# Feed-forward output of a hybrid decoder block: block products spread among plain units, last addend put into PSUM

### What does this kernel compute?

```python
D_MODEL, SEQ, FFN_HIDDEN = 2048, 256, 5632

def rms_norm(x, gain):
    xf = x.astype(jnp.float32)
    y = xf * lax.rsqrt(jnp.mean(xf * xf, axis=-1, keepdims=True) + RMS_EPS)
    return (y * gain.astype(jnp.float32)).astype(x.dtype)

    ...
    h = rms_norm(x, ffn_pre_gain[l])
    gt, up = jnp.split(h @ w_ffn_in[l], 2, axis=-1)
    x = x + rms_norm((jax.nn.silu(gt) * up) @ w_ffn_out[l], ffn_post_gain[l])
```

### What was edited?

The output stage gets its own step order. `out_segment` lists the plain units of both column chunks of a pair alternately, and `spread` lays the products among them one at a time (P1, P5, P6, P2, P7, P3, P4 of each group). The number of groups stays three in the first pair and four in the second, so the steps stay 53 and 56. Three raw slots are added for blocks and units of this stage. For the last pair, VectorE adds the fourth chunk's addend into its PSUM banks, and TensorE's last four units accumulate on it; the square, and the product with the gain, then read PSUM, the second after the first. In segment 2 of the feed-forward input, two pieces of VectorE work (`x_sums_lo(1)`, `hidden_turn(1)`) move to later steps.

```diff
-SLOTS = RING + EARLY_SLOTS + GROUP_SLOTS
+OUT_SLOTS = 3
+SLOTS = RING + EARLY_SLOTS + GROUP_SLOTS + OUT_SLOTS
+OUT_GROUPS = ((0, 1, 2), (0, 1, 2, 3))
...
+def out_segment(m):
+    groups = range(len(OUT_GROUPS[m]), 11)
+    plain = [(f"n{n}", UK * g + k) for g in groups[:-2] for n in range(2) for k in range(UK)]
+    plain += [(f"n{n}", UK * groups[-2] + k) for n in range(2) for k in range(2 * UK)]
+    products = [(kind, g) for g in OUT_GROUPS[m] for kind in ("P1", "P5", "P6", "P2", "P7", "P3", "P4")]
+    return spread(plain, products, len(plain) - 4 - 4 * m, 6 - 2 * m)
+
+def spread(plain, products, n, lead):
     order, done = [], 0
     for k, product in enumerate(products):
-        upto = LEAD + (k + 1) * (len(plain) - LEAD) // (len(products) + 1)
+        upto = lead + (k + 1) * (n - lead) // (len(products) + 1)
         order += plain[done:upto] + [product]
         done = upto
     return order + plain[done:]
...
+        if first[key] >= s_fo + 8 and last[key] < half:
+            slots += range(SLOTS - OUT_SLOTS + (last[key] >= outs[0].last["P1"]), SLOTS)
...
-                    if i > 1 and v == b.first + 1:
-                        if i == 2:
-                            x_sums_lo(1)
+                    if i == 2 and v == b.first + 3:
+                        x_sums_lo(1)
+                    if i > 1 and v == b.first + (5 if i == 2 else 1):
                         hidden_turn(i - 1)
...
+                    if m == 1 and v == b.last["P4"] + 2:
+                        dve.wait_ge(u_done, 2)
+                        dve.wait_ge(unit_used, b.last["P4"] + 1)
+                        for h in range(HALVES):
+                            v_.tensor_tensor(bank(1, h), bank(1, h), y3_part_of(3, h), ALU.add).then_inc(last_seeded, 1)
...
             for h in range(HALVES):
-                if h == 0:
-                    dve.wait_ge(acc0_full, G_FI + 4)
-                else:
-                    dve.wait_ge(unit_used, S_END)
-                v_.tensor_tensor(last_sum[:, h], bank(1, h), y3_part_of(3, h), ALU.add).then_inc(acc_taken[h], 1)
-                dve.wait_ge(acc_taken[h], G_FO + 4)
-                own.link(v_.tensor_tensor(yg3[:, h, 3 * NC:], last_sum[:, h], post_gain3[:, 3 * NC:], ALU.mult))
+                dve.wait_ge(squared, 41 + h)
+                own.link(v_.tensor_tensor(yg3[:, h, 3 * NC:], bank(1, h), post_gain3[:, 3 * NC:], ALU.mult))
                 dve.wait_ge(y3_std, h + 1)
                 own.link(v_.reciprocal(rstd[:, N_Y3, h:h + 1], rstd[:, N_Y3, h:h + 1]))
...
-            out_plain(0, 6, 0, 3, (G_FO, G_FO))
-            pe.wait_ge(up_taken, 22)
-            out_plain(6, 6, 1, 3, (G_FO, G_FO))
-            out_pair(12, 0, 0)
...
+            for m, b in enumerate(OUTS):
+                for v, (kind, g) in enumerate(b.order[:-4] if m else b.order, b.first):
...
+                    if kind == "n0":
...
+                        late_unit(v, [bank(0, h) for h in range(HALVES)], g, begin, hT_hi, hT_lo)
...
+                    if kind == "P5":
+                        pe.wait_ge(hs_lo, g + 1)
+                        late_product(v, side[:, 3], *sum_of(H_hi[g], H_lo[g], 0), begin)
...
+            pe.wait_ge(last_seeded, 2)
```

More of the change, by code:

```diff
@@ L78, in __init__ @@
     def __init__(self, i, first, order):
-        self.i, self.p, self.first, self.order = i, PAIRS[i], first, order
+        self.i, self.p, self.first, self.order = i, PAIRS[i] if i < 11 else 0, first, order
         self.end = first + len(order)
+        self.last = {kind: first + n for n, (kind, _) in enumerate(order)}
+        if i > 10:
+            return
         self.gates_end = first + sum(kind != "up" for kind, _ in order[:order.index(("up", 2 * PAIRS[i - 1] if i > 1 else 4))])
-        self.last = {kind: first + n for n, (kind, _) in enumerate(order)}
 def segment(i):
@@ L90, in segment @@
     products = [(kind, g) for kind in ("P1", "P5", "P6", "P2", "P7", "P3", "P4") for g in range(PAIRS[i] if i < 11 else 0)]
+    return spread(plain, products, len(plain), LEAD)
+def out_segment(m):
[5 more added lines that the diff above has]
+def spread(plain, products, n, lead):
     order, done = [], 0
     for k, product in enumerate(products):
-        upto = LEAD + (k + 1) * (len(plain) - LEAD) // (len(products) + 1)
+        upto = lead + (k + 1) * (n - lead) // (len(products) + 1)
         order += plain[done:upto] + [product]
@@ L105, in now @@
         return S_FI + len(steps)
-    for i in range(1, 12):
-        order = segment(i)
-        if i < 11:
+    for i in range(1, 14):
+        order = segment(i) if i < 12 else out_segment(i - 12)
+        if i != 11:
             bodies.append(Body(i, now(), order))
+        else:
+            s_fo = now() + len(order)
         at = {what: now() + n for n, what in enumerate(order)}
@@ L114, in late_units @@
                 steps.append([(kind, i - 1, g), 0, []])
+                continue
+            if kind in ("n0", "n1"):
+                steps.append([("out", 2 * (i - 12) + int(kind[1]), g), 0, []])
                 continue
@@ L127, in late_units @@
                 wanted.append((max(at["P6", g] + 1, v - 2), b11, b21, b11, at["P6", g] + 1, v))
[L128 to L155, removed]
     for number, (v, dst, minuend, subtrahend, splits, product) in enumerate(sorted(wanted, key=lambda w: w[0]), 1):
@@ L164, in late_units @@
             last[k] = S_FI + n
-    free = [S_FI - RING + 1 + k for k in range(RING)] + [0] * (SLOTS - RING)
+    outs = bodies[10:]
+    half = outs[1].last["P4"]
+    free = [S_FI - RING + 1 + k for k in range(RING)] + [0] * (SLOTS - RING - OUT_SLOTS) + [s_fo + 1] * OUT_SLOTS
     rounds = [S_FI // RING] * RING + [0] * (SLOTS - RING)
@@ L172, in late_units @@
         if bodies[1].first + 2 * RING <= first[key] and last[key] < bodies[7].end:
-            slots += range(RING + EARLY_SLOTS, SLOTS)
+            slots += range(RING + EARLY_SLOTS, SLOTS - OUT_SLOTS)
+        if first[key] >= s_fo + 8 and last[key] < half:
+            slots += range(SLOTS - OUT_SLOTS + (last[key] >= outs[0].last["P1"]), SLOTS)
         slot = min(slots, key=lambda k: free[k])
@@ L182, in late_units @@
         plan[S_FI + n] = place[key] + (t, [tuple(place[k] for k in a[:3]) + a[3:] for a in sums])
-    return loads, plan, bodies, s_fo, now()
-LATE_LOADS, LATE_STEPS, BODIES, S_FO, S_END = late_units()
+    return loads, plan, bodies[:10], outs, half, s_fo, now()
+LATE_LOADS, LATE_STEPS, BODIES, OUTS, HALF, S_FO, S_END = late_units()
 COUNT = [sum(p > 0 for p in PAIRS[:i + 1]) for i in range(11)]
@@ L243, in trunk @@
         raw = at("raw", 0, [RING, UK, NC])
-        late_raw = [raw[:, k] for k in range(RING)] + [at(f"raw{kb}", kb, [UK, NC])[:] for kb in (112, 116, 156, 160, 104, 148)]
+        late_raw = [raw[:, k] for k in range(RING)] + [at(f"raw{kb}", kb, [UK, NC])[:] for kb in (112, 116, 156, 160) + ((104, 148) if GROUP_SLOTS else ()) + (56, 64, 68)]
         w_hi = at("w_hi", 16, [RING, UK, NC], F32R)
@@ L1055, in y3_square @@
             def y3_square(n, h, src):
-                act.wait_ge(acc_taken[h], G_FO + n + 1)
+                if n < 3:
+                    act.wait_ge(acc_taken[h], G_FO + n + 1)
+                elif h == 0:
+                    act.wait_ge(acc0_full, G_FI + 3)
+                else:
+                    act.wait_ge(unit_used, S_END)
                 a_.activation(junk[:], src, ACT.Square, accum_out=ss[:, N_Y3 % 4, h, n:n + 1]).then_inc(squared, 1)
                 act.wait_ge(squared, 34 + 2 * n + h + 1)
[L1061 to L1087, removed]
@@ new lines, in sums_hi @@
+            def sums_hi(k):
+                if k == 1:
+                    act.wait_ge(h_blocked, 11)
+                if k == 2:
+                    act.wait_ge(hT_ready, 11)
+                if k == 3:
+                    act.wait_ge(unit_used, OUTS[1].first + OUTS[1].order.index(("P4", 0)) + 1)
+                act.wait_ge(hs_ready, k + 1)
+                a_.activation(H_hi[SUMS[k]][:].rearrange("p m q t -> p (m q t)"), H_f[:].rearrange("p m q t -> p (m q t)"),
+                              ACT.Copy).then_inc(hs_hi, 1)
@@ new lines, in _ @@
+            for m, b in enumerate(OUTS):
+                sums_at = {b.first + b.order.index(("P5", SUMS[k])) - 5: k for k in SUMS_OF[m]}
+                for v in range(b.first, b.end):
+                    if v == S_FO:
+                        hidden_hi(10)
+                    if v == S_FO + 16:
+                        hidden_hi(11)
+                    if v in sums_at:
+                        sums_hi(sums_at[v])
+                    if v == b.last["P1"] + 1:
+                        act.wait_ge(unit_used, b.last["P1"] + 1)
+                        act.wait_ge(hs_ready, SUMS_OF[m][-1] + 1)
+                        act.wait_ge(hs_lo, SUMS_OF[m][-1] + 1)
+                        a_.activation(yg3[:, 0, 2 * m * NC:(2 * m + 1) * NC], side[:, 2], ACT.Copy).then_inc(p1_copied, 1)
```

(140 more changed lines are left out.)

81 lines of the change are left out of this document (15 added, 66 removed).

### What does the profiler show before the change?

One profiled execution on the slowest core, in us unless ns is written; L12 is line 12 of the kernel. 1 busy time (PEld: TensorE's weight loads), 2 busy tenths in 40 slices (PEclk: granted clock), 3 DMA queues, 4 the chain that ended last, 5 costly groups with the idle time before them and its releaser, 6 DMA issues.

```text
span 1492.0 us, 19325 instructions
## 1 busy us (share of the span) xinstructions
PE 1480.0 (99%) x6694; PEld 1216.5 (82%) x6694; DVE 1123.5 (75%) x1317; ACT 855.1 (57%) x1045; POOL 151.9 (10%) x286
## 2 busy tenths in 40 slices
PE   9999999999999999999999999999999999999997
PEld 7888887888888888888888888888888888888886
DVE  6878988855554577657476878988888876887887
ACT  6645455565666544656678556666656654555654
POOL 0000000050220000000000202222220222000000
PEclk9999999999999999999999999999999999999999
DMA  9755555565565655866455676574756656656554
GB/s 333 241 185 180 182 175 191 187 210 186 187 194 170 239 184 183 335 190 212 166 188 179 195 246 216 174 250 162 253 190 209 216 193 202 230 171 210 198 197 169
DMA packets 89859, 305.08 MB, mean 204 GB/s; under 512 B 13056, under 2 KB 13568, under 8 KB 88768
## 3 DMA queue, kind: packets, MB, share of 16 engines
q1 hardware_dynamic: 80144, 285.12, 57.1%
q0 software_dynamic: 9216, 18.63, 3.8%
q10 hardware_dynamic: 432, 0.45, 0.1%
HBM read 294.19 MB, written 2.10 MB: 199 GB/s over the span
## 4 chain that ended last, share of the span: by engine, by line
PE 89%; DVE 6%; DMA 2%; ACT 1%; issue 1%; SPq 0%; DVEq 0%; ACTq 0%
PE acc L1872 10%; PE acc L1874 10%; PE acc L1873 10%; PE side L2219 3%; PE side L2221 3%; PE side L2220 3%; PE side L1872 3%; PE side L1874 3%; PE side L1873 3%; PE tr L1874 3%; PE tr L1872 3%; PE tr L1873 3%; DVE w_lo L1112 3%; DMA raw<-in_units 2%; PE tr L2219 2%; PE tr L2221 2%
## 5 line engine op out<-in xcount | busy, mean ns | idle before, releaser
L632 ACT ACTIVATE w_hi<-raw 128x1024 fp32r<-128x1024 f32 x312 | 329.0, 1060 | 267.1 <-PE side L2221 77.9
L1112 DVE TENSOR_TENSOR w_lo<-raw,w_hi 128x1024 fp32r<-128x1024 f32 x324 | 391.3, 1222 | 114.2 <-ACT w_hi L632 103.3
L1107 DVE TENSOR_TENSOR w_lo<-raw,w_hi 128x1024 fp32r<-128x1024 f32 x262 | 320.9, 1227 | 201.5 <-ACT w_hi L614 197.1
L614 ACT ACTIVATE w_hi<-raw 128x1024 fp32r<-128x1024 f32 x262 | 276.9, 1059 | 280.8 <-PE acc L1874 165.3
L1872 PE MATMUL acc<-w_hi,xT_hi 128*128 128x512 f32 x504 | 198.3, 393 | 0.5 <-DVE w_lo L1107 0.5
L1873 PE MATMUL acc<-w_lo,xT_hi 128*128 128x512 f32 x504 | 196.3, 389 | 0.0
L1874 PE MATMUL acc<-w_hi,xT_lo 128*128 128x512 f32 x504 | 196.3, 389 | 0.0
L588 POOL DMA_DIRECT2D hT_st<-h_blk x176 | 93.9, 542 | 490.1 <-DVE h_blk L1159 461.4
L1872 PEld LDWEIGHTS acc<-w_hi,xT_hi 128*128 128x128 f32 x504 | 94.6, 188 | 22.5 <-issue 2.6
L1874 PEld LDWEIGHTS acc<-w_hi,xT_lo 128*128 128x128 f32 x504 | 94.6, 188 | 20.0
L1873 PEld LDWEIGHTS acc<-w_lo,xT_hi 128*128 128x128 f32 x504 | 94.7, 188 | 19.1
(11 more groups left out here) (482 smaller groups left out, 2894.8 us busy)
## 6 DMA issues: line engine op xcount, KB each, us to landing
raw<-in_units SPq DMA_DIRECT2D x530, 512.0 KB, 4.2
hT_st<-h_blk POOLq DMA_DIRECT2D x176, 32.0 KB, 2.8
x_tok<-in_x SPq DMA_DIRECT2D x4, 512.0 KB, 5.8
qkT<-qk_blk POOLq DMA_DIRECT2D x64, 32.0 KB, 2.7
xres<-in_x POOLq DMA_DIRECT2D x1, 2048.0 KB, 10.1
m_raw<-in_mem_t POOLq DMA_DIRECT2D x1, 2048.0 KB, 8.6
mq<-in_mem POOLq DMA_DIRECT2D x1, 2048.0 KB, 15.4
x_raw<-in_x_t SPq DMA_DIRECT2D x6, 256.0 KB, 6.6
```

Of the source, the lines that this page charges most:

```text
L614: a_.activation(w_hi[:, j % RING], raw[:, j % RING], ACT.Copy).then_inc(hi_ready, 1)
L632: a_.activation(w_hi[:, v % RING], late_raw[slot], ACT.Copy).then_inc(hi_ready, 1)
L1107: v_.tensor_tensor(w_lo[:, s], raw[:, s], w_hi[:, s].bitcast(F32), ALU.subtract).then_inc(lo_ready, 1)
L1112: v_.tensor_tensor(lo[:, v % RING], late_raw[slot], hi[:, v % RING].bitcast(F32), ALU.subtract).then_inc(lo_ready, 1)
```

### How fast was the old version?

| what | value |
|---|---|
| time, median of 3 runs | 1492.89 us (1492.49 to 1493.49) |
| profiled execution: its own time | 1493.98 us |
| profiled execution: span | 1492.0 us |
| PE busy | 1480.0 us (99%) |
| DVE busy | 1123.5 us (75%) |
| ACT busy | 855.1 us (57%) |
| HBM | 199 GB/s over the span |

### What did the forecast say?

TensorE was taken to bound the kernel. Savings of 2.1 us (pauses), 1.0 us (segment 2) and 0.3 us (tail) summed to 3.4 us, about 1489.5 us, stated as 1489.7 us; range 1488.3 to 1492.8 us.

### What happened to the run time?

Change in run time: +0.58%.

| | before | changed |
|---|---|---|
| time, median | 1492.69 us (1492.33 to 1493.49) | 1501.52 us (1500.82 to 1502.10) |
| ratio of the changed kernel to before | | 1.0058 (95% interval 1.0041 to 1.0076) |
| profiled execution: time, span | 1493.98, 1492.0 us | 1502.10, 1500.4 us |
| start of the last matmul | 1483.59 us | 1492.33 us |
| from there to the end of the span | 8.4 us | 8.1 us |

What follows compares the result with a forecast made beforehand.

Steps and rivals of the forecast that it cites:

- TensorE bounds it, and the matmuls stay the same: Whole kernel, output stage too: TensorE is the limit; steps and matmuls keep their number, so only pauses and tail can shrink.
- The old pauses among the products in a row, 2.1 us, all come back: Output stage, first term: pauses where seven products stand in a row, taken as 2.1 us, are all regained.
- late loads, and VectorE short of time: Output stage, products in a row: VectorE needs about 2.3 us per product; four ring slots full of blocks stop loads.
- The steps were taken for too long: Output stage: 46 matmuls per undisturbed 10 us; six matmuls last about 2.3 us, a product with a plain unit some 7 us.
- Products stand one by one among plain units: Output stage: products laid singly among plain units, with three more slots, have some 7 us each for VectorE work.
- Segment 2 of the feed-forward input would gain 1.0 us: Feed-forward input, second term: moving two pieces of VectorE work from ahead of a late split saves 1.0 us.
- The tail gains 0.3 us: Kernel's end, third term: sum's start to reciprocal falls from 1.88 us to about 1.55 us, saving 0.3 us.
- The rival, blocks that live long and loads that queue (1497 us): Blocks live some 13 steps, loads queue behind late slots, TensorE waits: 1497 us; slower by over 0.2% had chance 0.08.

### Why was the prediction wrong?

The kernel was predicted at 1489.7 us and took 1501.5 us. Three terms are used below. A pause is what is over 0.227 us between the starts of two matmuls of TensorE. An operand's sums are the sums and differences of hidden-state blocks that the products P5, P6, P7 and P3 of a group multiply with; VectorE makes them, and they are split into a high part (ScalarE) and a low part (VectorE) as the weights are. A difference is that of two weight blocks. What was said, point by point:

- **TensorE bounds it, and the matmuls stay the same.** True: it is busy for 99% of both spans with 6694 matmuls. But for the tail, the whole difference is pauses and slowly clocked matmuls.
- **The old pauses among the products in a row, 2.1 us, all come back.** Their size was right (2.1 us by starts). But the pauses in the changed output stage are 9.4 us, slowly clocked matmuls included, so this term of minus 2.1 us came out as plus 7.3 us. This is the step that failed.
- **The reason given for it: late loads, and VectorE short of time.** The loads were read rightly. In the output stage ScalarE waited 23.5 us for loads before and 1.9 us after the change. What was missed is the other limit: how long one line of work from engine to engine takes against the steps of TensorE that it has to be hidden behind.
- **The steps were taken for too long.** An undisturbed 10 us was said to hold 46 matmuls. That counts those that run in it; 44 start. A product was said to last about 2.3 us on TensorE and a product with a plain unit 7 us, which fits the matmul's busy time of 0.389 us and not its spacing of 0.227 us: a product lasts 1.36 us and the two together 4.1 us. The Trainium skill, "TensorE: Matmul & The Clock Gate", section "Back-to-back issue gap", counts throughput by spacing too: its formula gives 216 ns at the full clock for an isolated matmul of 512 columns (an estimate), and its figure for a sustained stream with weight loads is about 131 ns. This trace shows 227 ns in such a stream, and the measurement decides. Against 4.1 us stand two low parts and now and then a difference of 1.22 us each: enough by total, but not where one waits for the other.
- **Products stand one by one among plain units.** Only in the first pair of column chunks, and even there the pauses grew, from 1.1 to 1.9 us. In the second, 28 products go among 20 plain units, and in three of its four groups P1 and P5 are neighbours. There P5's difference waits for P1's low part, and P6's difference, made early, stands ahead of the low part of the plain unit between: 6.2 us in line, and a pause of 1.0 us. This is read from the trace. The run that made every difference in its own product's step lost 17 us more, so it does not show that the place of P6's difference alone costs the 1.0 us.
- **The operand sums were left out of the sum.** In the changed kernel they stand six steps ahead of P5, without a run of plain units behind them. For the last group VectorE adds for 2.9 us while ScalarE waits in line for the result. This and the line behind it end in a pause of 2.8 us, the longest.
- **Segment 2 of the feed-forward input would gain 1.0 us.** It lost 1.4 us. The load of a block into a slot waits for the low part of the second group's sums, which the move made later. ScalarE then waits 5.4 us and VectorE 2.7 us for the block to land. With the move undone the kernel took 1499.9 us, 1.6 us less.
- **The tail gains 0.3 us.** It did: 0.4 us.
- **The rival, blocks that live long and loads that queue (1497 us).** It had the right sign and the wrong cause. A late load did cost time in segment 2, but because of the moved work; in the output stage ScalarE's waits for loads all but went, and TensorE's pauses end with splits, sums and one bank.

The main cause of the 8.8 us lost: the stream of split weights (difference, high part on ScalarE, low part on VectorE) can't keep ahead of TensorE where differences and operand sums put the two engines in turn and short products follow, not a run of plain units. With the differences of the output stage cut to one column the kernel took 1494.8 us, 6.7 us less; without the last group's sums 1497.8 us, 3.8 us less. These overlap and must not be added: the longest pause is shorter without either. With those sums made eight steps earlier it took 1502.1 us, so standing six steps ahead of P5 is not in itself what costs. With ScalarE's part alone one step later it took 1499.7 us, 1.9 us less; that is hardly outside the scatter, but the trace shows the wait fall from 2.7 to 1.6 us. Besides, the second column chunk starts two units into the stage, while its bank is still read: 1.1 us in the trace, and 0.65 us in time when it was undone, which is within the scatter.

The spreading in itself is not shown to cost anything. With the products in a row again and all else as changed, the kernel took 1506.3 us, 4.8 us more (3.9 us by the ratios to the kernel before). The kernel before had the same 28 differences and the same sums, ScalarE waited even longer for its differences (36.2 us against 25.2 us), and its pauses in the output stage were 2.1 us. So it owed its short pauses to more than its step order: its sums stood 10 to 32 steps ahead of their product, and its P5 was followed by P7, whose difference does not wait for P5's low part. How much each of these is worth was not tried alone, and neither was the spread order with them kept; this part of the cause stays open.

### What carries over to other kernels?

Count a step by the spacing of its matmuls, not by their busy time, and compare it with the longest line of dependent work that feeds it, not with the feeding engine's share. Work that one engine does for another in its program order (here operand sums) was not hidden among short steps in any place tried, and moving it among them moved the wait. Before moving a piece of work, look for loads and other engines that wait for its end.

### What did the runs show of the hardware?

A wait of TensorE can be followed by matmuls at the lower clock. After the idle 2.7 us before 1450.12 us of the changed kernel, about seven matmuls started 0.43 us apart, and from 1450 to 1453 us the granted clock was 0.50, so the lower of its two levels, 1.2 GHz. They cost 1.6 us over the normal spacing. After a wait of 3.3 us, in the kernel with the last group's operand sums made eight steps earlier, 13 did, for 2.7 us. In the kernel with the moved work of segment 2 put back, a wait of the same 2.7 us left the clock at 1.00. In the kernel with the products in a row again, TensorE had two waits of 1.8 us, which ended at 1462.6 and 1466.3 us, and from 1464 to 1470 us the clock was 0.50. The Trainium skill, "TensorE: Matmul & The Clock Gate", section "What's actually happening", tells of the same two levels and of counts of slow matmuls that differ between runs of one kernel. The traces agree on the levels; here the fall differs between kernels with the same wait, which is why the 1.6 us of it is not a sure part of the loss. Where the clock stayed up, a pause of 1.0 us stood behind P5 that the slow matmuls had hidden, so the fall was worth some 0.6 us.
